# A delta-rule level's first product: two chunks on the whole array instead of one in each column half

## The chip, the cores and the metric

One Trainium2 chip, eight cores, one program on all of them. Each core computes 128 of the 1024 tokens and is given the frame of tokens up to its own; no core waits for another. The metric is the device time in microseconds (us) of the slowest core, lower is better.

## What is computed

A decoder block on 1024 tokens of width 1024, in fp32. The part that matters here is the gated DeltaNet branch, with 8 heads of 128 and chunks of 64 in the reference:

```python
L = jnp.where(strict, jnp.einsum('bhncd,bhnsd->bhncs', k_beta, k) * decay, 0.0)
rhs = jnp.concatenate([v_beta, k_beta * jnp.exp(g)[..., None]], axis=-1)
sol = lax.linalg.triangular_solve(L, rhs, left_side=True, lower=True, unit_diagonal=True)
...
def step(S, xs):
    v_new = u_i - jnp.einsum('bhcd,bhde->bhce', w_i, S)
    ...
```

Beside it stand a stick-breaking attention over 8 heads, gated merging, an output projection and a ConvFFN.

## The kernel before, in words

The kernel works with chunks of 128 tokens (`TB` = 8 chunks in the frame). For each head it needs the inverse of a unit lower triangular matrix of 128 x 128 in each chunk. DVE inverts the diagonal blocks of 8 x 8 by elimination (up to line 733, tile `Y`), and then four levels, 3 to 6, double the block size from 8 to 128. A level has two products on PE:

- the first product P (line 537): for each chunk `n`, the 64 columns of the masked matrix `C` (tiles `C0`, `C1`, made by POOL at line 777) that belong to the upper half of each pair of blocks, against the 64 columns of the current inverse (`Y` or `Y2`) that belong to the lower half. The contraction runs over 128 partitions, the result has 64 x 64 elements. An even chunk goes to partitions 0 to 63 of PSUM bank `dbank[0]`, an odd one to partitions 64 to 127, so each has one column half of the PE array: `placed(n)` gives the half and the column block.
- four transposes of the other half of the inverse (line 540) into `dbank[1]`, two chunks in each.
- ACT copies P into the tile `R` (line 576, the helper `out`), as the two diagonal blocks of 64 x 64 of a 128 x 128 matrix for two chunks. The blocks off the diagonal stay zero from a memset at the start. DVE copies the transposes into `X` (line 742).
- the second product (line 546): four products of 128 x 128, `X` against `R`, whose result DVE subtracts into the next inverse (line 747).

After the levels the chunks follow one another with the state `S` (lines 551, 557, 567).

Each engine has its own program, in the order of slots that a head walks through (`pe_attn`, `pe_delta`, `pe_project` for slot t, then t + 1). Slots 12 to 19 hold the levels, two slots each: the first with P and the transposes, the second with the second product. `PARTS_IN_SLOT` puts two parts of the next head's projection into each of these slots, six products of 128 x 512 (line 325, fp32r, in three terms) that keep PE at work while ACT and DVE copy. The next head's three own units (line 289, fp32, weights `wo` by DMA) come in slot 11. For head 7 there is no next head; gate units (line 289) fill its slots, and their weights share the DMA with those of the later stages.

Semaphores order the engines. PE's part of a level waits for the inverse of the level before (DVE), for `C` (POOL) and for ACT's copy of the kept half; ACT waits for P, DVE for the transposes, and the second product for both copies:

```python
if part == 1:
    pe.wait_ge(delta_act, step(h, D_ACT, f"P{level}"))
    pe.wait_ge(delta_vec, step(h, D_DVE, f"X{level}"))
```

Of the kernel before, what the change touches and what calls it, by code (L numbers as in the profile page):

```python
# [14 lines left out]
P = 128  # L15
# [101 lines left out]
def step(h, table, name):  # L117

    return h * len(table) + table[name]


def build(nc, x_t, norm1, w_frame, w_own, w_ab, conv, a_log, dt_bias, dn_norm, w_tail, norm2,
          ffn_conv, norm_f, out):
    KB, T = x_t.shape[1], x_t.shape[2]
    D = KB * P
    TB = T // P
# [12 lines left out]
    with whole:  # L139
# [24 lines left out]
        Cs, Ys = [C0, C1], [Y, Y2]  # L164
# [40 lines left out]
        dbank = [psum[:, 6, :], psum[:, 7, :]]  # L205
# [22 lines left out]
        def chunk(n):  # L228
            return slice(n * P, (n + 1) * P)
# [212 lines left out]

        def first(n):
            return slice(n * P // 2, (n + 1) * P // 2)

        def second(n):
            return slice(T // 2 + n * P // 2, T // 2 + (n + 1) * P // 2)

        def to_next(tile, level, r, dst):

            s = 1 << level
            if level == LEVELS - 1:
                return tile.rearrange("p (n i) -> p n i", i=s), dst.rearrange("p (n r i) -> p n r i", r=2, i=s)[:, :, r, :]
            return (tile.rearrange("p (g q i) -> p g q i", q=2, i=s),
                    dst.rearrange("p (q g r i) -> p g q r i", q=2, r=2, i=s)[:, :, :, r, :])

        def placed(n):

            return slice(n % 2 * P // 2, (n % 2 + 1) * P // 2), n // 2

        def level_at(t):
            if LEVEL_SLOT <= t < CHUNK_SLOT:
                return FIRST_LEVEL + (t - LEVEL_SLOT) // 2, (t - LEVEL_SLOT) % 2
            return None, None
# [8 lines left out]
        def pe_delta(pe, h, t):  # L475
# [37 lines left out]
            if t == 7:  # L513
                for i in (0, 1):
                    pe.wait_ge(delta_vec, step(h, D_DVE, f"D{i}"))
                    for q in range(4):
                        mm = pe.matmul(z_pair[i][:, chunk(q)], ck[:, chunk(4 * i + q)], ck[:, chunk(4 * i + q)],
                                       start=True, stop=True)
                    mm.then_inc(delta_products, 1)
            if t == 8:  # L520
                for n, cols in OWN_COLS.items():
                    mm = pe.matmul(dbank[0][:, 2 * P + cols.start:2 * P + cols.stop], ck[:, chunk(n)], nq[:, cols],
                                   start=True, stop=True)
                mm.then_inc(delta_products, 1)
            level, part = level_at(t)
            if part == 0:
                pe.wait_ge(delta_vec, step(h, D_DVE, f"Y{level - 1}" if level > FIRST_LEVEL else "y"))
                pe.wait_ge(delta_pool, step(h, D_POOL, f"C{level}"))
                if level > FIRST_LEVEL:
                    pe.wait_ge(delta_act, step(h, D_ACT, f"K{level - 1}"))  # L530
                else:
                    pe.wait_ge(delta_vec, step(h, D_DVE, "at"))
                    pe.wait_ge(delta_act, step(h, D_ACT, "eg"))
                y = Ys[(level - 1) % 2]
                for n in range(TB):
                    rows_, q = placed(n)
                    mm = pe.matmul(dbank[0][rows_, first(q)], Cs[level % 2][:, first(n)], y[:, second(n)], start=True, stop=True)  # L537
                mm.then_inc(delta_products, 1)
                for q in range(TB // 2):
                    tr = pe.transpose(dbank[1][:, chunk(q)], y[:, chunk(q)], identf[:, :])  # L540
                tr.then_inc(delta_products, 1)
# [3 lines that stand above are left out]
                for q in range(TB // 2):  # L545
                    mm = pe.matmul(dbank[1][:, chunk(q)], X[:, chunk(q)], R[:, chunk(q)], start=True, stop=True)  # L546
                mm.then_inc(delta_products, 1)
            n, part = chunk_at(t)
            if part == 0:
                pe.wait_ge(delta_vec, step(h, D_DVE, f"s{n - 1}" if n else "s_init"))  # L550
                pe.matmul(dbank[1][:, chunk(0)], ck[:, chunk(n)], S[:, :], start=True,  # L551
                          stop=True).then_inc(delta_products, 1)
            if part == 1:
                pe.wait_ge(delta_vec, step(h, D_DVE, f"r{n}"))
                if n == 0:
                    pe.wait_ge(delta_act, step(h, D_ACT, f"K{LEVELS - 1}"))
                pe.matmul(dbank[1][:, chunk(1)], Y[:, chunk(n)], rr[:, :], start=True,  # L557
                          stop=True).then_inc(delta_products, 1)
            if part == 2:
                pe.wait_ge(delta_act, step(h, D_ACT, f"vn{n}"))  # L560
                if n in OWN_COLS:
# [3 lines left out]
                    mm = pe.matmul(dbank[0][:, cols], vnew[:, :], decT[:, cols], start=False, stop=True)  # L565
                if n < TB - 1:
                    mm = pe.matmul(dbank[1][:, chunk(2)], kd[:, chunk(n)], vnew[:, :], start=True, stop=True)  # L567
                mm.then_inc(delta_products, 1)
            if t == NORM_SLOT + 1:
                pe.wait_ge(delta_act, step(h, D_ACT, "sqo"))  # L570
                pe.matmul(dbank[1][:, 0:OWN], ones[:, :], osq[:, :], start=True,
                          stop=True).then_inc(delta_products, 1)

        def act_delta(act, h, t):
            def out(dst, src, func=ACT.Copy, **kw):
                return act.activation(dst, src, func, **kw)  # L576

            def col(table, n):
                return tab[:, h, table, n:n + 1]

            if t == 0:
                act.wait_ge(delta_products, step(h, D_PE, "k1"))
                for n in range(TB):
                    last = out(X[:, chunk(n)], side_bank[n // 4][:, chunk(n % 4)], ACT.Square, accum_out=sums[:, 1, n:n + 1])
                last.then_inc(delta_act, 1)
                act.wait_ge(delta_act, step(h, D_ACT, "sqk"))
                out(logs[:, 1, :], sums[:, 1, :], ACT.Ln, bias=eps[:, :]).then_inc(delta_act, 1)
            if t == 1:
                act.wait_ge(delta_products, step(h, D_PE, "q"))
                for n in (0, 1):  # L590
                    last = out(eg[:, chunk(n)], dbank[0][:, chunk(n)], ACT.Square, accum_out=sums[:, 0, n:n + 1])
                last.then_inc(delta_act, 1)
                act.wait_ge(delta_act, step(h, D_ACT, "sqq"))
                out(logs[:, 0, 0:2], sums[:, 0, 0:2], ACT.Ln, bias=eps_q[:, :], scale=float(P)).then_inc(delta_act, 1)
                act.wait_ge(delta_act, step(h, D_ACT, "lnk"))
                out(inv[:, :], logs[:, 1, :], ACT.Exp, scale=-0.5).then_inc(delta_act, 1)
            if t == 3:
                out(ck[:, :], nk[:, :]).then_inc(delta_act, 1)
                act.wait_ge(delta_vec, step(h, D_DVE, "nb"))
                for i in (0, 1):  # L600
                    for q in range(4):
                        n = 4 * i + q
                        last = out(kd[:, chunk(n)], side_bank[i][:, chunk(q)], scale=col(EGL, n))
                    last.then_inc(delta_act, 1)
            if t == 5:
                act.wait_ge(delta_products, step(h, D_PE, "gq"))
                out(eg[:, O0:2 * P], dbank[1][:, O0:2 * P], ACT.Exp).then_inc(delta_act, 1)
                act.wait_ge(delta_vec, step(h, D_DVE, "D1"))
                out(dec, dec, ACT.Exp, scale=-1.0).then_inc(delta_act, 1)
            if t == 6:  # L610
                act.wait_ge(delta_vec, step(h, D_DVE, "T"))
                out(decT[:, O0:2 * P], decT[:, O0:2 * P], ACT.Exp).then_inc(delta_act, 1)
                for i in (0, 1):
                    act.wait_ge(delta_products, step(h, D_PE, f"v{i}"))
                    for q in range(4):
                        n = 4 * i + q
                        last = out(vb[:, chunk(n)], side_bank[i][:, chunk(q)], scale=col(BETA, n))
                    last.then_inc(delta_act, 1)
            level, part = level_at(t)
            if part == 0:  # L620
                act.wait_ge(delta_products, step(h, D_PE, f"P{level}"))
                for g in (0, 1):
                    rows_ = placed(g)[0]
                    last = out(R[rows_, :].rearrange("p (q g i) -> p q g i", g=2, i=P // 2)[:, :, g, :],
                               dbank[0][rows_, 0:T // 4].rearrange("p (q i) -> p q i", i=P // 2))
                last.then_inc(delta_act, 1)

                kept, there = to_next(Ys[(level - 1) % 2][:, 0:T // 2], level, 0, Ys[level % 2])
                out(there, kept).then_inc(delta_act, 1)
            n, part = chunk_at(t)  # L630
            if part == 1:
                act.wait_ge(delta_products, step(h, D_PE, f"vn{n}"))
                out(vnew[:, :], dbank[1][:, chunk(1)]).then_inc(delta_act, 1)
            if t == NORM_SLOT:
                act.wait_ge(delta_products, step(h, D_PE, f"ds{TB - 1}"))
                out(osq[:, :], dbank[0][:, O0:2 * P], ACT.Square).then_inc(delta_act, 1)
            if t == NORM_SLOT + 1:
                act.wait_ge(delta_products, step(h, D_PE, "ss"))
                out(orow[:, :], dbank[1][:, 0:OWN], ACT.Ln, bias=eps[:, :], scale=1.0 / P).then_inc(delta_act, 1)
                act.wait_ge(delta_act, step(h, D_ACT, "lno"))  # L640
                out(orow[:, :], orow[:, :], ACT.Exp, scale=-0.5).then_inc(delta_act, 1)
# [1035 lines left out]
```

## Time and profile before

| | |
|---|---|
| runs shown, us | 929.04 and 961.51, median 945.28 |
| the profiled execution, us | 930.58 |
| its span on core 6, the slowest, us | 928.6 |
| spans of the eight cores, us | 913.5 to 928.6 |
| PE busy (weight loads: PEld) | 95% (80%) of the span |
| DVE, ACT, POOL busy | 59%, 40%, 29% |
| mean of the granted PE clock, core 6 | 0.939 |

In the profile, PE is the matrix engine and PEld its weight load, which can run beside a product; DVE, ACT and POOL are the vector, scalar and general engines, SP issues the DMAs. Products are pipelined, so they are best read by their starts: a product of 0.27 us may be followed by the next one 0.11 us later. The granted clock is the share of full speed that PE was given, 1.00 being 2.4 GHz.

### The profile page before, as it was taken

Reading aid. Unit: us, or ns where it says so; the run is one execution under the profiler, and the core shown is the slowest. Engines: PE = TensorE matmul, PEld = TensorE weight load, DVE = VectorE, ACT = ScalarE, POOL = GpSimd, SP = SyncE. Lnnn points to the kernel's source line nnn. Section 1 sums busy time; section 2 is a strip of 40 time slices with the busy share of each in tenths; the row PEclk is TensorE's granted clock in tenths of the full one; section 3 lists DMA queues with packets and bytes.
Section 4 is the critical chain, followed back from the end, with each engine's and each line's share of the span. In section 5 each row is a group of like instructions: output and inputs, shape, how many; then the busy total and the mean of one; then the engine's idle time right before and its main releaser. Section 6 shows DMA issues by size and latency. Waiting matters only on the chain. (4 is left out here: it accounts for less than half of the span.)

```text
span 928.6 us, 14738 instructions; the slowest of 8 cores (913.5 to 928.6 us)
## 1 busy us (share of the span) xinstructions
PE 879.2 (95%) x5648; PEld 745.1 (80%) x5648; DVE 549.0 (59%) x1294; ACT 371.1 (40%) x887; POOL 264.9 (29%) x228
## 2 busy tenths in 40 slices
PE   5899999999999999999999999999979999999997
PEld 3568877887787788778868877877868999999996
DVE  6273767478476737847673774767354222666665
ACT  6236352724444372434437243443723200422222
POOL 3632233124222313322241332224020000444442
PEclk9898999999999999999999999999989988888887
DMA  8303210030021003002100300210058277677771
GB/s 254 114 2 132 69 49 24 24 91 24 24 88 49 23 24 91 24 23 81 57 24 24 91 24 24 71 43 1 1 170 261 77 250 242 228 272 271 265 278 71
DMA packets 21845, 91.85 MB, mean 99 GB/s; under 512 B 3088, under 2 KB 4368, under 8 KB 16016
## 3 DMA queue, kind: packets, MB, share of 16 engines
q1 hardware_dynamic: 21776, 90.92, 30.1%
q8 instruction: 45, 0.74, 0.3%
q14 instruction: 24, 0.20, 0.1%
HBM read 90.38 MB, written 0.52 MB: 98 GB/s over the span
## 5 line engine op out<-in xcount | busy, mean ns | idle before, releaser
L325 PE MATMUL psum<-n_hi,w_hi 128*128 128x512 f32 x512 | 232.9, 455 | 15.1 <-DVE n_lo L1232 10.8
L325 PE MATMUL psum<-n_hi,w_lo 128*128 128x512 f32 x512 | 204.2, 399 | 0.0
L325 PE MATMUL psum<-n_lo,w_hi 128*128 128x512 f32 x512 | 203.7, 398 | 0.0
L325 PEld LDWEIGHTS psum<-n_hi,w_hi 128*128 128x128 f32 x512 | 98.7, 193 | 30.9 <-issue 16.1
L325 PEld LDWEIGHTS psum<-n_hi,w_lo 128*128 128x128 f32 x512 | 97.4, 190 | 23.0
L325 PEld LDWEIGHTS psum<-n_lo,w_hi 128*128 128x128 f32 x512 | 98.9, 193 | 13.0 <-issue 2.8
L267 POOL TENSOR_TENSOR w_lo<-w_raw,w_hi 128x1024 fp32r<-128x1024 f32 x31 | 74.6, 2407 | 95.9 <-ACT w_hi L261 95.9
L777 POOL TENSOR_TENSOR scratch<-scratch,level_mask 128x512 f32<-128x512 f32 x32 | 38.1, 1202 | 210.2 <-PE psum L537 111.1
L1441 PEld LDWEIGHTS psum<-scratch,ring 128*128 128x128 f32 x704 | 96.5, 219 | 1.7
L1441 PE MATMUL psum<-scratch,ring 128*128 128x130 f32 x704 | 96.9, 305 | 0.0
L289 PE MATMUL psum<-n_own,wo 128*128 128x130 f32 (+1 forms) x640 | 86.8, 294 | 7.1 <-PEq L949 5.1
L289 PEld LDWEIGHTS psum<-n_own,wo 128*128 128x128 f32 x640 | 83.5, 208 | 9.0 <-DVE nsk L393 5.5
L576 ACT ACTIVATE R<-psum 64x256 f32<-64x256 f32 x64 | 24.2, 378 | 137.3 <-PE psum L537 136.9
L576 ACT ACTIVATE vnew<-psum 128x128 f32<-128x128 f32 x64 | 17.8, 278 | 125.4 <-PE psum L557 125.2
L1428 POOL TENSOR_TENSOR w_lo<-ring,w_hi 128x1024 fp32r<-128x1024 f32 x15 | 35.3, 2353 | 87.6 <-ACT w_hi L1526 87.6
L1591 DVE SCALAR_TENSOR_TENSOR scratch<-scratch,taps 128x128 f32<-128x128 f32 x88 | 53.2, 605 | 3.4 <-DVE scratch L1587 0.3
L302 DVE SCALAR_TENSOR_TENSOR nv<-pre,cwt,nv 128x512 f32<-128x512 f32 x48 | 47.0, 980 | 0.1
L757 DVE SCALAR_TENSOR_TENSOR S<-S,tab,psum 128x128 f32<-128x128 f32 x56 | 19.2, 343 | 42.1 <-PE psum L567 42.1
L302 DVE SCALAR_TENSOR_TENSOR nk<-pre,cwt,nk 128x512 f32<-128x512 f32 x48 | 42.8, 892 | 0.4
L433 POOL TENSOR_TENSOR nv<-nv,sig 128x512 f32<-128x512 f32 x16 | 21.0, 1312 | 74.8 <-ACT sig L341 74.8
L576 ACT ACT_TABLE_LOAD x32 | 41.1, 1283 | 0.6
L753 DVE SCALAR_TENSOR_TENSOR rr<-psum,tab,scratch 128x128 f32<-128x128 f32 x64 | 22.2, 348 | 31.5 <-PE psum L551 31.5
(268 smaller groups left out, 1574.6 us busy)
## 6 DMA issues: line engine op xcount, KB each, us to landing
ring<-w_tail SPq DMA_DIRECT2D x45, 1024.0 KB, 6.2
wo<-w_own SPq DMA_DIRECT2D x40, 512.0 KB, 4.8
w_raw<-w_frame SPq DMA_DIRECT2D x32, 512.0 KB, 3.6
scratch<-x_t SPq DMA_DIRECT2D x16, 256.0 KB, 8.6
x_own<-x_t SPq DMA_DIRECT2D x1, 520.0 KB, 12.6
nfw<-norm_f SPq DMA_DIRECT2D x1, 512.0 KB, 3.8
out<-scratch SPq DMA_DIRECT2D x2, 256.0 KB, 2.1
taps<-ffn_conv SPq DMA_DIRECT2D x1, 66.0 KB, 3.8
```

The source lines that it names most:

```text
L267: pool.tensor_tensor(w_lo[U % 2][:, :, :], w_raw[U % 2][:, :, :], w_hi[U % 2][:, :, :].bitcast(F32), ALU.subtract).then_inc(lo_split, 1)
L289: mm = pe.matmul(own_bank(O, width), wo[O % OWN_RING][:, k, :], act_rows[:, k, QOWN - width:QOWN], start=(k == 0), stop=(k == KB - 1))
L302: v.scalar_tensor_tensor(out=y, in0=x, scalar=w[:, DN_TAPS - 1 - j:DN_TAPS - j], in1=y, op0=ALU.mult, op1=ALU.add).then_inc(taps, 1)
L325: mm = pe.matmul(gemm_bank[half], w[U % 2][:, k, :], a[:, k, halves(half)], start=(k == 0 and j == 0), stop=(k == KB - 1 and j == 2))
L433: pool.tensor_tensor(y[:, halves(half)], y[:, halves(half)], sig[:, halves(half)], ALU.mult).then_inc(silus, 1)
L576: return act.activation(dst, src, func, **kw)
L753: v.scalar_tensor_tensor(out=rr[:, :], in0=dbank[1][:, chunk(0)], scalar=col(NBEG, n), in1=vb[:, chunk(n)], op0=ALU.mult, op1=ALU.add).the ...
L757: v.scalar_tensor_tensor(out=S[:, :], in0=S[:, :], scalar=col(EGLAST, n), in1=dbank[1][:, chunk(2)], op0=ALU.mult, op1=ALU.add).then_inc(d ...
L777: pool.tensor_tensor(Cs[level % 2][:, 0:T // 2].rearrange("p (n b s) -> p n b s", n=TB, b=nb), dec.rearrange("p (n b r s) -> p n b r s", n ...
L1428: pool.tensor_tensor(d_lo[f % DOWN_RING][:, :, :], landed(pool, down_unit(f)), d_hi[f % DOWN_RING][:, :, :].bitcast(F32), ALU.subtract).th ...
L1441: mm = pe.matmul(tail_bank(q)[:, 0:OWN], w[:, k, :], src[:, k, :], start=(k == 0), stop=(k == KB - 1))
L1591: v.scalar_tensor_tensor(out=cv[i], in0=upre[i][:, HALO - j:OWN - j], scalar=w[:, 2 - j:3 - j], in1=cv[i], op0=ALU.mult, op1=ALU.add).then ...
```

## The change

The loop over eight chunks becomes a loop over four pairs of chunks. The stationary operand has the 128 columns of two chunks, and so has the moving one, so a product gives a 128 x 128 result on the whole array. Its two diagonal blocks of 64 x 64 are the two products of before; the blocks off the diagonal pair one chunk's `C` with the other's inverse and are not read. `dbank[0]` is now written in all of its 512 columns, and ACT's two copies read from each partition half the blocks that belong to it. What the copies write is the same. The helpers `first` and `second` are gone, so later lines are numbered 6 lower.

```diff
-                for n in range(TB):
-                    rows_, q = placed(n)
-                    mm = pe.matmul(dbank[0][rows_, first(q)], Cs[level % 2][:, first(n)], y[:, second(n)], start=True, stop=True)
+                for q in range(TB // 2):
+                    mm = pe.matmul(dbank[0][:, chunk(q)], Cs[level % 2][:, chunk(q)], y[:, T // 2 + q * P:T // 2 + (q + 1) * P],
+                                   start=True, stop=True)
                 mm.then_inc(delta_products, 1)
...
                 for g in (0, 1):
                     rows_ = placed(g)[0]
                     last = out(R[rows_, :].rearrange("p (q g i) -> p q g i", g=2, i=P // 2)[:, :, g, :],
-                               dbank[0][rows_, 0:T // 4].rearrange("p (q i) -> p q i", i=P // 2))
+                               dbank[0][rows_, :].rearrange("p (q g i) -> p q g i", g=2, i=P // 2)[:, :, g, :])
```

PE's order around level 4 of the first head, before (`scratch` holds the matrices of the levels, `n_hi`, `n_lo`, `w_hi` and `w_lo` are the projection's operands; a row names the output's shape and a count):

```order
299 L325 MATMUL psum<-n_hi,w_lo 128x512
300 L537 MATMUL psum<-scratch 64x64 x8
301 L540 MATMUL psum<-identf,scratch 128x128 x4
302 L325 MATMUL psum<-n_hi,w_hi 128x512
303 L325 MATMUL psum<-n_lo,w_hi 128x512
```

The same place after:

```order
299 L325 MATMUL psum<-n_hi,w_lo 128x512
300 L530 MATMUL psum<-scratch 128x128 x4
301 L534 MATMUL psum<-identf,scratch 128x128 x4
302 L325 MATMUL psum<-n_hi,w_hi 128x512
303 L325 MATMUL psum<-n_lo,w_hi 128x512
```

Eight products in two column halves have become four on the whole array; nothing moves past them.

PE's order at levels 3 and 4 of the last head, before, where gate products (`wo`) stand in place of the projection (`nsv` is the attention's v, transposed there):

```order
2024 L289 MATMUL psum<-n_own,wo 128x130 x32
2025 L537 MATMUL psum<-scratch 64x64 x8
2026 L540 MATMUL psum<-identf,scratch 128x128 x4
2027 L289 MATMUL psum<-n_own,wo 128x130 x3
2028 L793 MATMUL psum<-identf,nsv 128x128 x8
2029 L546 MATMUL psum<-R,scratch 128x128 x4
```

And after:

```order
2024 L289 MATMUL psum<-n_own,wo 128x130 x32
2025 L530 MATMUL psum<-scratch 128x128 x4
2026 L534 MATMUL psum<-identf,scratch 128x128 x4
2027 L289 MATMUL psum<-n_own,wo 128x130 x3
2028 L787 MATMUL psum<-identf,nsv 128x128 x8
2029 L540 MATMUL psum<-R,scratch 128x128 x4
```

Again only the one row differs. The orders of DVE, ACT, POOL and SP are the same in both kernels.

## Rows read from the trace of the kernel before

**Rows 1.** Spans of the cores and their mean granted clock.
```profile
core 0: 913.5 us, clock 0.961
...
core 6: 928.6 us, clock 0.939
```

**Rows 2.** The page: busy time of the engines, and the chain by engine.
```profile
PE 879.2 (95%) x5648; PEld 745.1 (80%) x5648; DVE 549.0 (59%) x1294; ACT 371.1 (40%) x887; POOL 264.9 (29%) x228
...
PE 24%; DMA 2%; DVE 0%; ACT 0%; issue 0%; DVEq 0%; ACTq 0%
```

**Rows 3.** Busy time by stretch, core 6: length, engines (instructions), clock, DMA, GB/s.
```profile
238.00:319.00 81.00, 78.23 (x504) 64.07 (x503) 52.52 (x126) 36.76 (x93) 22.67 (x17) 0.99 0.15 46
```

**Rows 4.** Line 537: durations (min/median/max), and what ended PE's idle time before it.
```profile
L537 PE MATMUL psum<-scratch x512: 222/222/290, 115.1 to 702.3; 128*64 128x64 f32 x171
...
  DVE scratch L733: 11.6, 16
...
  DVE scratch L747: 0.9, 3
```

**Rows 5.** Timeline, first head, levels 3 and 4: start, length, engine, line [idle before].
```profile
117.82 1.04 PE L793 MATMUL psum<-identf,nsv 128*128 128x128 f32 x8
...
118.69 1.06 PE L546 MATMUL psum<-R,scratch 128*128 128x128 f32 x8
...
119.50 0.48 PE L325 MATMUL psum<-n_hi,w_hi 128*128 128x512 f32 x1
...
120.76 0.40 PE L325 MATMUL psum<-n_hi,w_lo 128*128 128x512 f32 x1
...
121.09 0.69 PE L537 MATMUL psum<-scratch 128*64 128x64 f32 x16
...
121.70 0.66 PE L540 MATMUL psum<-identf,scratch 128*128 128x128 f32 x4
121.82 0.77 ACT L576 ACTIVATE R<-psum 64x256 f32<-64x256 f32 x2 [2.28 <-PE psum L537]
121.87 1.17 POOL L777 TENSOR_TENSOR scratch<-scratch,level_mask 128x512 f32<-128x512 f32 x1 [4.73 <-PE psum L537]
...
122.11 0.47 PE L325 MATMUL psum<-n_hi,w_hi 128*128 128x512 f32 x1
...
122.40 0.69 DVE L742 COPY scratch<-psum 128x512 f32<-128x512 f32 x1 [1.26 <-PE psum L540]
...
123.35 0.40 PE L325 MATMUL psum<-n_hi,w_lo 128*128 128x512 f32 x1
...
123.59 1.05 PE L546 MATMUL psum<-R,scratch 128*128 128x128 f32 x8
```

**Rows 6.** Timeline of PE, first head, level 3.
```profile
115.11 0.76 PE L537 MATMUL psum<-scratch 128*64 128x64 f32 x16 [0.62 <-DVE scratch L733]
115.81 0.75 PE L540 MATMUL psum<-identf,scratch 128*128 128x128 f32 x4
116.29 0.52 PE L325 MATMUL psum<-n_hi,w_hi 128*128 128x512 f32 x1
```

**Rows 7.** Stretches of core 6 as in rows 3: level 3, and levels 4 to 6.
```profile
113.00:116.30 3.30, 2.68 (x33) 2.38 (x31) 3.20 (x9) 0.37 (x1) 0.33 (x1) 0.81 0.73 196
116.30:136.00 19.70, 19.70 (x150) 16.12 (x149) 12.86 (x22) 9.14 (x17) 5.69 (x4) 1.00 0.15 54
```

**Rows 8.** Timeline of PE, last head, levels 3 and 4.
```profile
690.07 0.94 PE L289 MATMUL psum<-n_own,wo 128*128 128x130 f32 x6 [0.27 <-DMA wo<-w_own]
...
693.55 0.69 PE L537 MATMUL psum<-scratch 128*64 128x64 f32 x16
694.17 0.66 PE L540 MATMUL psum<-identf,scratch 128*128 128x128 f32 x4
694.66 1.44 PE L289 MATMUL psum<-n_own,wo 128*128 128x130 f32 x8
```

**Rows 9.** Waits of PE in 680 to 745 us: us in total, times, longest.
```profile
PE psum L289 <- DMA wo<-w_own: 1.9, 2, 1.7
```

More of the change, by code:

```diff
@@ L440, in pool_project @@
                 pool.tensor_tensor(ng[h % 2][:, :], ng[h % 2][:, :], sig_o[:, :], ALU.mult).then_inc(silus, 1)
[L445 to L449, printed above, removed]
         def to_next(tile, level, r, dst):
```

## The prediction

> **What bounds the kernel now.** I read the spans of the cores first: the eight cores run the same program in 913.5 to 928.6 us, and core 6 is the slowest [rows 1]. The kernel's time for that execution is 930.58 us, 2.0 us more than core 6's span. Of the two other runs shown, one took 929.04 and one 961.51 us, and 945.28 is their middle; the profiled execution stands beside the lower one, so I sum against 930.58.
>
> Next the page's busy times and its chain: PE is busy 95% of the span, and PE also makes up nearly all of the chain that ended last (24% of the span against 2% for DMA, all others 0%) [rows 2]. Then the busy time by stretch: one whole head in the middle of the kernel, 238 to 319 us, has PE busy 78.23 of 81 us [rows 3]. So a head is a queue of PE work in program order with few holes, and a longer group of products there pushes all that follows.
>
> Then the line that changes, the first product P of a level (L537). It has 512 instructions in the trace, twice the 256 products of the code (8 heads, 4 levels, 8 chunks): an fp32 product runs as two passes. PE stood idle ahead of it for DVE's block inverse (L733) 16 times, counting the weight load and the product of each of 8 heads: that is level 3. Ahead of 3 others it waited for DVE's L747; the rest follow PE work directly [rows 4]. There are 21 of those, levels 4 to 6 of heads 0 to 6, and they look alike; one stands in rows 5.
>
> **The change, part by part.** PE gets 4 products of 128 x 128 for 8 of 64 x 64 output. The moving columns are the same in number (8 x 64 and 4 x 128), and so is the contraction over 128 partitions. What changes is that a column half of the array worked on one chunk beside the other half, and now both halves work on two chunks, computing two off-diagonal blocks that nobody reads.
>
> *Levels 4 to 6, heads 0 to 6.* Before, in rows 5: the last projection product starts at 120.76, P's 16 passes at 121.09, the four transposes at 121.70, the next projection product at 122.11. That is 0.33 + 0.61 + 0.41 = 1.35 us. Two things are to be seen. First, the pairs overlap: 16 passes of 64 columns started within 0.61 us, 38 ns each. For 128 columns on the whole array the nearest rows are the transposes of L793 (8 from 117.82 to 118.69, 109 ns each) and the products of L546 (8 passes from 118.69 to 119.50, 101 ns each, the last one cut short by the projection behind it). Half of 109 is 55 ns, so 38 ns for half as many columns means two halves at work together. Second, entering and leaving the half-array form costs something: from the last projection product to P there are 0.33 us, but only 0.24 us to L546 in the whole-array form (123.35 to 123.59).
>
> After, I replace P by 8 passes of the whole array. The 16 instructions of L793 and L546 together take 119.50 - 117.82 = 1.68 us and end in front of the same projection product. Twelve (8 passes of P, 4 transposes) take 1.68 - 4 x 0.109 = 1.24 us. With a lead-in of 0.24 the stretch is 1.48 us against 1.35: +0.13 us. Over 21 levels, 21 x 0.134 = **+2.8 us**.
>
> A rule of the Trainium skill is weighed here: *TensorEngine Tiling (Array Packing)*, "Key Properties", says that a change of the tiling mode drains the engine. The 0.33 against 0.24 us agrees [rows 5]; by that rule alone, with nothing lost in streaming, the level would get shorter by those 0.09 us and the drain behind P. The same list says that different tiles run weight loads and products in parallel, and that speaks against the change; the 38 ns per pass agree with it. By the first alone the sum would be a gain, by both it is the small loss above.
>
> *Level 3, heads 0 to 6.* Here PE has just run the 24 own products, and the granted clock of core 6 is 0.81 (between the 1.2 and the 2.4 GHz level) in 113 to 116.3 us, and 1.00 (the 2.4 GHz level) from there to 136 us [rows 7]. P starts when DVE is done, so the drain ahead of it lies in a wait already and saves nothing. P and the transposes take 116.29 - 115.11 = 1.18 us [rows 6]. The transposes take 0.48 us there and 0.41 in rows 5, a factor of 1.17; 1.24 x 1.17 = 1.46 us after, +0.28 us each, 7 x 0.28 = **+1.9 us**.
>
> *Head 7* fills its gaps with gate products (L289). P and the transposes take 694.66 - 693.55 = 1.11 us [rows 8]; twelve at 109 ns are 1.31, +0.20 us on three levels, **+0.6 us**. Its level 3 runs into a wait for a gate weight of 0.27 us (690.07), which covers its 0.20.
>
> *Edits at nothing.* ACT's copy into R now reads blocks of 64 with gaps of 64; its two copies moved 64 x 256 each in 0.77 us together. They end at 122.59, while DVE's copy of the transposes, which the second product waits for as well, ends at 122.40 + 0.69 = 123.09 [rows 5]. P ends about 0.2 us later relative to those transposes, so 0.3 us of cover is left; beyond that each us of ACT costs PE one. POOL's mask for the level after next (1.17 us from 121.87) starts as much later, with a level in between. DVE, ACT, POOL and SP get no instruction more or less, and no wait is added.
>
> Sum: 2.8 + 1.9 + 0.6 = 5.3 us, **930.58 + 5.3 = 935.9, say 936 us** (+0.6%).
>
> *Bounds of the one cost not shown*, a whole-array pass of P in its place. Low: if a pass cost no more than two half passes in a row, 2 x 38 = 77 ns, P takes 0.61 instead of 0.87; levels 4 to 6 then gain 0.13 each, level 3 0.03, head 7 0.06: 3.1 us in all, 927.5. High: if every pass went at the slower rate of level 3 (109 x 1.17 = 128 ns, 0.15 us more per P) levels 4 to 6 cost 0.28, head 7 0.35: 5.9 + 1.9 + 1.1 = 8.9 us, 939.5. I take 109 ns, the two nearest rows in the same stage and clock.
>
> **The rivals.** *A, the forecast*: streaming of the two halves is lost, drains are won back, PE hands the rest on: 936 us.
>
> *B, drains decide.* If the halves only took turns and most of P's 0.61 us is change-over, the low bound holds: 927.5 us. For it speaks the 0.09 us of the lead-in; against it that 16 passes at 55 ns would be 0.88 us even with no change-over.
>
> *C, the delay is swallowed*: 930.6 us. PE waits for DVE at level 3 of each head. For it: 11.6 us stand against that line in both queues [rows 4]. Against it: the wait is ahead of the products that grow, and what DVE does for the next head's wait starts from PE products of that head. Head 7's other wait for a gate weight (1.9 us in two) could cover its 0.6 [rows 9].
>
> *D, the slow side: the clock.* P now keeps both halves at work for twice as long. Behind the own products core 6's granted clock was 0.81 [rows 7]. If the levels behind them stayed at 0.81, the 19.7 us of 116.3 to 136 would take 24.3, 4.6 us a head, 32 us in seven heads: 968 us. It decides from three heads on (14 us plus the 5.3 pass 2%). Against it: L793 and L546 put 16 whole-array instructions in a row there, and the stretch had 1.00.
>
> That the change isn't what it says is excluded: the order shows 4 products of 128 x 128 in each place, and nothing else.
>
> **How the numbers follow.** A 0.74, B 0.10, C 0.08, D 0.06; 0.02 for a gain over 2% by something I don't see. The range runs from B (927) to 947, which D would reach if it held in between two and three heads (935.9 + 2.4 x 4.6), so it holds A with its bounds, B and C. 2% is about what a measurement here tells from no change: 18.6 us. A, B and C lie within it: faster 0.02, same 0.92, slower 0.06.
>
> **What would show it.** In the changed profile: 256 instructions of P, 108 to 112 ns apart; from P's start to the transposes about 0.87 us instead of 0.61; a lead-in of 0.24 instead of 0.33; the level at 1.48 instead of 1.35 us; the projection products between them as before. A P of 0.7 us or less would be B. A head as long as before with longer levels would be C. A granted clock under 1.00 between the levels would be D. If the second product began to wait for ACT's copy, my cover was wrong.

## The result and the profile after

The changed kernel takes 934.37 us in the middle of eleven runs (933.38 to 935.5), the kernel before 928.89 in the middle of ten. The ratio is 1.0061, with a 95% interval of 1.0049 to 1.0072: slower by 0.6%, within the 2% of no change. The 945.28 us that stood as the time before was the middle of two executions, of which the one at 961.51 was disturbed, 3.5% above the other; such executions are left out of the ratios, and of the times of the experiments below. The profiled execution after has a span of 933.5 us on core 6 and took 935.5; the one before had 928.6 and 930.58 [rows 1].

The page after, the engines' busy times, against [rows 2]:

```profile
PE 883.8 (95%) x5392; PEld 757.1 (81%) x5392; DVE 549.9 (59%) x1294; ACT 371.9 (40%) x887; POOL 266.1 (29%) x228
```

PE has 256 instructions fewer and is busy 4.6 us more (883.8 - 879.2). The other engines do what they did. The changed line by itself, against [rows 4]; its name is L530 now:

```profile
L530 PE MATMUL psum<-scratch x256: 270/275/421, 115.2 to 710.1; 128*128 128x128 f32 x128
...
  DVE scratch L727: 13.2, 16
```

The 512 passes have become 256, and one item of the list of the kernel before is gone: its weight load stood idle for 7.7 us in 21 places with no shown reason ("issue"), ahead of the column-half form in levels 4 to 6. Now the weight load goes straight on from the projection.

The timeline of level 4 in the first head, against [rows 5]:

```profile
121.27 0.39 PE L325 MATMUL psum<-n_hi,w_lo 128*128 128x512 f32 x1
121.50 1.05 PE L530 MATMUL psum<-scratch 128*128 128x128 f32 x8
122.39 0.60 PE L534 MATMUL psum<-identf,scratch 128*128 128x128 f32 x4
122.74 0.48 PE L325 MATMUL psum<-n_hi,w_hi 128*128 128x512 f32 x1
```

Read by starts: lead-in 0.23 us (0.33 before), P 0.89 (0.61 before), transposes 0.35 (0.41 before), together 1.47 against 1.35. Both ways that the forecast named are there: the streaming is longer, the change-overs are gone. What ACT and DVE do behind it:

```profile
122.59 0.77 ACT L570 ACTIVATE R<-psum 64x256 f32<-64x256 f32 x2 [2.54 <-PE psum L530]
...
123.03 0.69 DVE L736 COPY scratch<-psum 128x512 f32<-128x512 f32 x1 [1.38 <-PE psum L534]
...
124.22 1.05 PE L540 MATMUL psum<-R,scratch 128*128 128x128 f32 x8
```

ACT's strided read takes the same 0.77 us and ends at 123.36, DVE's copy at 123.72. The second product starts 0.23 us behind the last projection product, as it would without any wait, so the cover held.

Level 3 of the same head, against [rows 6], and the stretches with their granted clock, against [rows 7]:

```profile
115.16 1.36 PE L530 MATMUL psum<-scratch 128*128 128x128 f32 x8 [0.67 <-DVE scratch L727]
116.34 0.70 PE L534 MATMUL psum<-identf,scratch 128*128 128x128 f32 x4
116.78 0.53 PE L325 MATMUL psum<-n_hi,w_hi 128*128 128x512 f32 x1
```

```profile
113.00:116.80 3.80, 3.13 (x25) 2.92 (x23) 3.67 (x11) 0.25 (x1) 0.20 (x1) 0.81 0.77 179
116.80:137.00 20.20, 20.20 (x126) 17.54 (x125) 12.53 (x20) 9.28 (x17) 5.81 (x4) 0.99 0.14 48
```

P and the transposes take 1.62 us here against 1.18: +0.44, where 0.28 had been forecast. The granted clock is nearly the one of before: 0.81 in the stretch of level 3, 0.99 against 1.00 in the levels behind it. (PE's instruction counts in brackets are lower by the 8 and the 24 passes of P that fell away.)

The last head, against [rows 8]:

```profile
694.40 1.16 PE L530 MATMUL psum<-scratch 128*128 128x128 f32 x8 [0.33 <-DVE scratch L727]
...
696.37 0.94 PE L289 MATMUL psum<-n_own,wo 128*128 128x130 f32 x6 [0.37 <-DMA wo<-w_own]
...
699.85 1.16 PE L530 MATMUL psum<-scratch 128*128 128x128 f32 x8
...
701.28 0.61 PE L289 MATMUL psum<-n_own,wo 128*128 128x130 f32 x4
```

P and the transposes of level 4 take 701.28 - 699.85 = 1.43 us against 1.11. And one row of the kernel before that was not shown, the same place of its last head:

```profile
688.53 0.69 PE L537 MATMUL psum<-scratch 128*64 128x64 f32 x16 [0.34 <-DVE scratch L733]
```

From the first head's level 3 to the last one's there are 694.40 - 115.16 = 579.24 us after and 688.53 - 115.11 = 573.42 before: 5.8 us more in seven heads, 0.83 each. From there to the end it is 933.5 - 694.4 = 239.1 after and 928.6 - 688.5 = 240.1 before. So on core 6 the seven heads cost more than the whole change does, and the part behind gives 1 us back although its four levels are longer by 0.3 us each. Only the first of the two is alike on all cores of these two executions: there the seven heads are longer by 4.4 to 5.8 us, while the part behind them changes by anything from -3.3 (core 5) to +7.4 us (core 2).

### The profile page after: what moved, and what is told of

Read it like the earlier page. It is cut to its first block and busy times, and to the rows that moved or that the text cites. A ratio compares the mean times of both kernels' runs of the same rounds, so it can differ in the third digit from the quotient of the medians.

```text
span 933.5 us, 14226 instructions; the slowest of 8 cores (922.1 to 933.5 us)
## 1 busy us (share of the span) xinstructions
PE 883.8 (95%) x5392; PEld 757.1 (81%) x5392; DVE 549.9 (59%) x1294; ACT 371.9 (40%) x887; POOL 266.1 (29%) x228
## 5 line engine op out<-in xcount | busy, mean ns | idle before, releaser
L741 DVE TENSOR_TENSOR scratch<-scratch,psum 128x512 f32<-128x512 f32 x32 | 22.0, 687 | 34.4 <-PE psum L540 34.4
L530 PEld LDWEIGHTS psum<-scratch 128*128 128x128 f32 x256 | 33.8, 197 | 10.2 <-DVE scratch L727 7.4
## 6 DMA issues: line engine op xcount, KB each, us to landing
x_own<-x_t SPq DMA_DIRECT2D x1, 520.0 KB, 14.5
```

Source lines behind the costliest of these rows:

```text
L530: mm = pe.matmul(dbank[0][:, chunk(q)], Cs[level % 2][:, chunk(q)], y[:, T // 2 + q * P:T // 2 + (q + 1) * P], start=True, stop=True)
L741: v.tensor_tensor(there, old, change, ALU.subtract).then_inc(delta_vec, 1)
```

## Experiments

Theory S: two chunks side by side in the column halves stream at almost twice the rate; the whole-array form loses that, wins back the change-overs, and pays for a first weight load where PE comes out of a wait. Rivals: most of P was change-over and the halves took turns (B), the difference is spread evenly or lies elsewhere (E), the clock (D), head 7 is swallowed by other waits (W). Chips differ in their level (the kernel before took 900 to 922 us on those used here), so each ratio is to the kernel before on the same chip.

**What one more P costs.** Two runs price the products without the change-overs, each by issuing the products of P twice with the same values.

```diff
-                for n in range(TB):
+                for n in 2 * list(range(TB)):
```

> The kernel before with all of P's products issued twice (same values). This prices the products without the change-overs: theory S has 8 more pairs at 58 ns, 0.47 us a level, +15 us in 32 levels (ratio 1.016). Rival B (most of the 0.61 us is change-over): half of that or less.

```diff
-                for q in range(TB // 2):
+                for q in 2 * list(range(TB // 2)):
```

> The changed kernel with all of P's products issued twice (same values). Theory S: 8 more passes at 111 ns, 0.89 us a level, +28 us over the changed kernel, ratio to the kernel before about 1.037. Rival B: the same addition as for the column halves.

Measured: column halves 934.29 us, ratio 1.0148 (1.013 to 1.0165), +13.9 us; whole array 956.13 us, ratio 1.0385 (1.0367 to 1.0403), +35.7 us, of which the change itself is 0.6% or 5.6. Timeline of core 0, level 4, of the halves issued twice:

```profile
116.28 1.15 PE L537 MATMUL psum<-scratch 128*64 128x64 f32 x32
117.36 0.66 PE L540 MATMUL psum<-identf,scratch 128*128 128x128 f32 x4
```

and of the whole array issued twice:

```profile
116.04 1.95 PE L530 MATMUL psum<-scratch 128*128 128x128 f32 x16
117.82 0.60 PE L534 MATMUL psum<-identf,scratch 128*128 128x128 f32 x4
```

P goes from 0.61 to 1.08 us in the one, from 0.89 to 1.78 in the other. Sixteen more half passes cost 0.47 us, about 58 ns a pair; eight more whole passes cost 0.89, 111 ns each. So the streaming loses 0.42 us a level, and of P's 0.61 us before, 0.47 was streaming and 0.14 change-over. B falls.

**Two halves at work together.**

```diff
-                    mm = pe.matmul(dbank[0][rows_, first(q)], Cs[level % 2][:, first(n)], y[:, second(n)], start=True, stop=True)
+                    mm = pe.matmul(dbank[0][0:P // 2, first(n)], Cs[level % 2][:, first(n)], y[:, second(n)], start=True, stop=True)
```

(and ACT reads partitions 0 to 63 for both diagonal blocks.)

> The kernel before, but all eight chunks of P in the same column half (partitions 0 to 63 of the bank), so that no two can run side by side; the same 16 passes of 64 columns. Theory S: passes are 55 to 60 ns apart instead of pairs every 58, P goes from 0.61 to about 1.08 us, +0.47 us x 32 = 15 us, ratio about 1.016. Rival B (the halves took turns before, and most of P was change-over): nothing changes, ratio 1.000.

Measured: 935.31 us, ratio 1.0127 (1.0096 to 1.0157). Timeline of core 0, level 4:

```profile
115.99 1.15 PE L537 MATMUL psum<-scratch 128*64 128x64 f32 x16
117.07 0.66 PE L540 MATMUL psum<-identf,scratch 128*128 128x128 f32 x4
```

P takes 1.08 us for the same 16 passes, as expected of theory S and as in the run with twice the work in both halves. The total, 11.7 us, is less than the 15 expected, and its interval ends at 14.5; the heads show the price nearly in full, with 83.06 us from one to the next on core 0 against 81.23 before (this distance is read below), 0.46 us a level.

**The change-over.** One more product of 64 moving columns between P and the transposes of the changed kernel, once in a column half, once on the whole array; it writes a part of P again with the same values.

```diff
+                mm = pe.matmul(dbank[0][0:P // 2, 0:P // 2], Cs[level % 2][:, 0:P // 2], y[:, T // 2:T // 2 + P // 2], start=True, stop=True)
```

> The changed kernel with one more 64 x 64 product in column half 0 between P and the transposes, which writes one block of P again with the same values: two passes and two change-overs a level. Theory S: change-overs cost about 0.09 us in and 0.1 to 0.15 out, the passes 0.06 each: a level of 1.48 us becomes 1.75 to 1.85, +9 to +12 us against the changed kernel, ratio to the kernel before 1.015 to 1.019. Without a cost of change-overs: two passes of 0.06, +3.8 us, ratio 1.010.

```diff
+                mm = pe.matmul(dbank[0][:, 0:P // 2], Cs[level % 2][:, 0:P], y[:, T // 2:T // 2 + P // 2], start=True, stop=True)
```

> Control for the run with one more column-half product: the changed kernel with one more product of 64 moving columns between P and the transposes, but on the whole array, so without change-overs. Theory S: two passes of 0.06 to 0.11 us, a level of 1.48 us becomes 1.60 to 1.70, against 1.89 with the change-overs. If it came to 1.85 or more, the change-overs cost nothing and it is the small product itself.

Timelines of core 0, level 4; the half array:

```profile
115.85 0.39 PE L325 MATMUL psum<-n_hi,w_lo 128*128 128x512 f32 x1
116.08 1.05 PE L530 MATMUL psum<-scratch 128*128 128x128 f32 x8
117.06 0.33 PE L532 MATMUL psum<-scratch 128*64 128x64 f32 x2
...
117.73 0.48 PE L325 MATMUL psum<-n_hi,w_hi 128*128 128x512 f32 x1
```

and the whole array:

```profile
116.81 0.40 PE L325 MATMUL psum<-n_hi,w_lo 128*128 128x512 f32 x1
117.04 1.05 PE L530 MATMUL psum<-scratch 128*128 128x128 f32 x8
117.93 0.33 PE L532 MATMUL psum<-scratch 128*128 128x64 f32 x2
...
118.47 0.48 PE L325 MATMUL psum<-n_hi,w_hi 128*128 128x512 f32 x1
```

From the last projection product to the next, 117.73 - 115.85 = 1.88 us and 118.47 - 116.81 = 1.66, against 1.47 without the product. The small product costs 0.19 us on the whole array and 0.41 in a column half, 0.22 us more for the same columns, so the change-over has a price of its own. Two half passes in one half stream in 0.12 us at the 58 ns of the run above; by that, going into the half-array form and out again costs 0.41 - 0.12 = 0.29 us. This is an estimate, as the small product on the whole array costs more than its streaming, too; by the difference of the two runs it is 0.22. The 1.88 us lie a little above the 1.75 to 1.85 expected, the 1.66 within their 1.60 to 1.70. The runs took 939.49 (ratio 1.0182, 1.0139 to 1.0225) and 930.97 us (one run).

**Where in the kernel.** The whole-array form in a part of the levels:

```diff
+                if level == FIRST_LEVEL:
+                    for q in range(TB // 2): ...
+                else:
+                    for n in range(TB): ...
```

> Only level 3 takes two chunks on the whole array; levels 4 to 6 keep a chunk in each column half. Theory S (streaming of two halves is lost, change-overs are won back, and behind a wait the first weight load of the whole-array form is not hidden): level 3 (P and transposes) on the slowest core goes from 1.18 to 1.62 us as in the changed kernel, 7 x 0.44 = 3.1 us, with head 7 between 2.8 and 3.4; levels 4 to 6 stay at 1.35. Ratio about 1.0033. Rival E (the 5.5 us between the kernels are spread evenly over the 32 levels, or lie outside them): 8 of 32 levels, +1.4 us, ratio 1.0015.

and with `level > FIRST_LEVEL`:

> Only levels 4 to 6 on the whole array, level 3 in column halves. Theory S: 21 levels x 0.13 = 2.7 us in heads 0 to 6, and up to 1.0 in head 7, of which waits for gate weights may swallow a part: +2.7 to +3.7 us, ratio 1.003 to 1.004; a level lasts 1.48 us, level 3 stays at 1.18. Rival E: 24 of 32 levels, +4.1 us, ratio 1.0044. With the run of level 3 alone the two should add up to the changed kernel's 1.006.

Measured: level 3 alone 924.05 us, ratio 1.0012 (0.9996 to 1.0027); levels 4 to 6 alone 925.78, 1.0033 (1.0018 to 1.0048). By these totals S and E stay undecided: the second interval holds S's price and E's 1.0044, and the first holds E's 1.0015 and ends just short of S's 1.0033. On this chip core 6 has the slower level 3 (1.62 us) in only four of seven heads and 1.35 against 1.03 in the others, so S's price there is 4 x 0.44 + 3 x 0.32 = 2.7 us; 1.1 was measured, with up to 2.5 in the interval. The sum of both, 1.0045, is less than 1.0061 and within their intervals.

The traces decide it, by the time from one head to the next, in which head 7 and the stages behind it have no part. The rows are the first projection product behind level 3 in head 0 and in head 6, on core 0, where level 3 has a granted clock of 1.00. Before:

```profile
109.49 0.48 PE L325 MATMUL psum<-n_hi,w_hi 128*128 128x512 f32 x1
...
596.87 0.48 PE L325 MATMUL psum<-n_hi,w_hi 128*128 128x512 f32 x1
```

level 3 alone on the whole array:

```profile
110.61 0.47 PE L325 MATMUL psum<-n_hi,w_hi 128*128 128x512 f32 x1
...
599.96 0.47 PE L325 MATMUL psum<-n_hi,w_hi 128*128 128x512 f32 x1
```

levels 4 to 6 alone:

```profile
111.36 0.48 PE L325 MATMUL psum<-n_hi,w_hi 128*128 128x512 f32 x1
...
601.22 0.48 PE L325 MATMUL psum<-n_hi,w_hi 128*128 128x512 f32 x1
```

and the changed kernel:

```profile
113.04 0.48 PE L325 MATMUL psum<-n_hi,w_hi 128*128 128x512 f32 x1
...
604.88 0.48 PE L325 MATMUL psum<-n_hi,w_hi 128*128 128x512 f32 x1
```

A sixth of the distance is a head: 81.23 us before, 81.56 with level 3, 81.64 with levels 4 to 6, 81.97 with all four. That is +0.33, +0.41 and +0.74 us. S asks for 0.32 and 3 x 0.13 = 0.39; E, with an even share for each level, for a quarter and three quarters of 0.74, which is 0.19 and 0.56. So E falls, and the two parts add up.

**The same chip, with and without head 7.**

> The changed kernel once more, beside the next two on one chip. Theory S: ratio 1.005 to 1.007; a head (level 3 to level 3) 0.72 us longer than before where the clock at level 3 is 1.00, 0.83 where it is 0.81.

```diff
-                for q in range(TB // 2): ...
+                if h < HEADS - 1:
+                    for q in range(TB // 2): ...
+                else:
+                    for n in range(TB): ...
```

> The whole-array form in heads 0 to 6, the column halves in head 7. Theory S with head 7 paid in full: 4 levels x 0.32 = 1.3 us less than the changed kernel, ratio 0.0014 lower. Rival W (head 7's levels run into waits for gate weights that come anyway): the time of the changed kernel, ratios equal within 0.0007.

Measured: the changed kernel 906.36 us, ratio 1.0064 (1.0051 to 1.0076); without head 7 905.16 us, 1.0053 (1.0037 to 1.0069). The difference of 0.0011 lies between the two expectations and is smaller than either interval is wide; this doesn't settle how much of head 7's 1.3 us is swallowed. The first run settles something else. A head there takes 81.99 us on core 0, 0.74 more than the 81.25 that cores 0 to 3 of the kernel before have in the middle, where 0.72 was expected. And this chip is granted nearly the full clock:

```profile
core 4: 904.9 us, clock 0.989
```

and the levels run as on the other chips (core 4, level 3):

```profile
110.16 1.16 PE L530 MATMUL psum<-scratch 128*128 128x128 f32 x8 [1.17 <-DVE scratch L727]
111.15 0.60 PE L534 MATMUL psum<-identf,scratch 128*128 128x128 f32 x4
111.51 0.48 PE L325 MATMUL psum<-n_hi,w_hi 128*128 128x512 f32 x1
```

The ratio is the same with hardly any of the lower clock in it, so rival D, the clock, is not what makes the 0.6%. It adds to level 3 where it is low: +0.44 us there on core 6 of the first chip, +0.32 here (1.35 against 1.03).

**The first weight load.** 24 idle transposes ahead of level 3's wait.

```diff
+                if level == FIRST_LEVEL:
+                    pe.wait_ge(delta_vec, step(h, D_DVE, "at"))
+                    pe.wait_ge(delta_act, step(h, D_ACT, "eg"))
+                    for i in range(24):
+                        pe.transpose(dbank[0][:, chunk(i % 4)], ck[:, chunk(i % 4)], identf[:, :])
```

> The changed kernel with 24 idle transposes ahead of level 3's wait, so that PE comes to it after DVE is done (they replace a wait and take longer than it; the result is the same). Theory S with the weight load: P of level 3 takes 0.89 us at a clock of 1.00 instead of 0.995 (1.05 instead of 1.18 at 0.81), as in levels 4 to 6, since its first weight load goes under the product before. Rival: P of level 3 is longer for another reason (its operands, what DVE and ACT do beside it): 0.995 stays.

Timeline of core 0, level 3 (916.43 us, one run):

```profile
111.00 0.97 PEld L535 LDWEIGHTS psum<-scratch 128*128 128x128 f32 x8
111.11 1.06 PE L535 MATMUL psum<-scratch 128*128 128x128 f32 x8
112.00 0.60 PE L539 MATMUL psum<-identf,scratch 128*128 128x128 f32 x4
```

P takes 0.89 us, where the same clock gave 0.99 behind a wait (110.16 to 111.15 above). Here the first weight load begins 0.11 us ahead of the first product. Behind the wait, in the run above (core 4), it begins with it:

```profile
110.16 0.97 PEld L530 LDWEIGHTS psum<-scratch 128*128 128x128 f32 x8 [1.36 <-DVE scratch L727]
```

So the 0.10 us are the first weight load: it waits for DVE as the product does, and where PE arrives early nothing hides it. The column halves took 0.61 to 0.62 us in both places [rows 5, 8]: in level 4 of the first head their first load and first product both begin at 121.09, so it was exposed there too.

**A use of it.** In the kernel before, level 3's transposes need only the half of the inverse that DVE writes first. They can go ahead of P, into PE's wait for the other half (DVE now signals after each of its two instructions).

```diff
-                for n in range(TB): ...
-                for q in range(TB // 2):
-                    tr = pe.transpose(...)
+                for q in range(TB // 2):
+                    tr = pe.transpose(...)
+                if level == FIRST_LEVEL:
+                    pe.wait_ge(delta_vec, step(h, D_DVE, "y"))
+                for n in range(TB): ...
```

> The kernel before with the transposes ahead of P, and at level 3 waiting only for the first of the two DVE instructions that write the inverse, so that they run in PE's wait for the second. Theory S: change-overs lie around P wherever it stands, levels 4 to 6 stay at 1.33 to 1.40 us; at level 3 the 0.41 us of transposes leave the path after the wait, 8 x 0.41 = 3.3 us gained, ratio 0.9965. If the change-over from P straight into the projection costs more than from P to the transposes by 0.1 us, 21 x 0.1 = 2 us of it are lost.

and with the order turned round at level 3 alone:

> The kernel before with the transposes ahead of P at level 3 alone, where they wait only for the first of DVE's two instructions; levels 4 to 6 as before. From the run with all levels turned round: 0.41 us less after the wait in heads 0 to 6 (2.9 us) without the 0.03 us lost on each of 21 levels there. Ratio 0.9965 to 0.997. If the slower levels were not what cost that run its gain, 0.9987 again.

Measured: 899.36 us, ratio 0.9987 (0.9978 to 0.9996), and 918.47 us, 0.9988 (0.9967 to 1.0008). The first beats the kernel before by a little, the second by no more than its interval. Neither brings the 0.3% expected. Timeline of the second, core 0:

```profile
111.35 0.69 PE L544 MATMUL psum<-scratch 128*64 128x64 f32 x16
111.97 0.50 PE L325 MATMUL psum<-n_hi,w_hi 128*128 128x512 f32 x1
...
113.23 0.39 PE L325 MATMUL psum<-n_hi,w_lo 128*128 128x512 f32 x1
113.57 1.07 PE L798 MATMUL psum<-identf,nsv 128*128 128x128 f32 x8
```

After P's wait only P's 0.62 us are left, as meant. But from the first projection product to the next step (the transposes of `nsv`) there are 1.60 us, where core 0 of the kernel before has 1.48 (109.49 to 110.97), with a last gap of 0.34 instead of 0.24: of the 0.41 us that were moved, 0.12 are lost at once behind P. The heads agree. On core 0 one takes 80.94 us in the second run and 81.15 in the first, against 81.23: 0.3 us gained at level 3, of which the first run gives up 0.2 again, 0.07 on each of the levels 4 to 6. Seven times 0.3 is 2.1 us or 0.23%, within the second run's interval; its middle shows only half of it.

## Why the prediction was right or wrong

**The base.** The text forecasts +0.6% and 936 us; measured are +0.61% and 934.37. The first step that failed is "so I sum against 930.58", which let one execution stand for the kernel's level. Ten have their middle at 928.89, 1.7 us lower. And 936 lies below the 945.28 us that stood as the time before, so the number by itself said that the kernel gets faster, while the sum said +5.3 us; the text gives 936 us and +0.6% side by side and does not say which of the two holds. The measured change is +5.5 us. That the 5.3 is so near is partly luck: two terms of the sum were too small, and the delay did not reach the end in full.

**Levels 4 to 6.** The term of +0.134 us a level measured 0.13 (0.23 + 0.89 + 0.35 against 0.33 + 0.61 + 0.41) on all 21 levels. The mechanism is what the runs priced (the 38 ns per pass of the text held 0.14 us of change-over; a pair streams in 58 ns): 0.42 us of streaming lost, and 0.3 won back: 0.10 ahead of P, 0.14 in it and 0.06 in the transposes, about the 0.29 of the run with a small product in the other form.

**Level 3.** The term was mis-sized: +0.28 forecast, +0.44 measured, 3.1 us instead of 1.9 in seven heads on core 6. Two things were left out. Replacing P by twelve instructions taken from the middle of a stream lost the first weight load, 0.10 us at full clock. And the factor of 1.17 came from the transposes of before, whose 0.41 us at full clock held a change-over; without one they took 0.35 us in level 4 and 0.44 in level 3, a factor of 1.25, near the clock's 1 / 0.81 = 1.23. That the change-over goes less with the clock is a reading of these two pairs, not tested by itself.

**Head 7.** Mis-sized in the same way: +0.32 us on a level instead of +0.20, as P's weight load waits there for DVE (0.9 us in three) [rows 4]. That its level 3 would be covered by the wait for a gate weight didn't hold on core 6: the wait grew from 0.27 [rows 8] to 0.37 us.

**The end.** The text passed every delay on to the end. With the terms as measured, 2.7 + 3.1 + 1.3 = 7.1 us would have come; 5.5 did, with 4.6 to 6.7 in the interval. On core 6 the two traces show where it went. Behind head 7's levels the delay was 8.0 us (the products of `nsk` and `nsq` start at 711.63 before and 719.63 after). Then one wait for a gate weight took 1.66 us before and 0.54 after, 1.1 us given back. PE's waits for these weights:

```profile
PE psum L289 <- DMA wo<-w_own: 1.5, 3, 0.5
```

against 1.9 us in two [rows 9]. And right behind the long wait the kernel before was granted less of its clock than the changed one at the same work, the first row here being before and the second after (columns as in rows 3):

```profile
720.12:724.02 3.90, 3.90 (x19) 3.90 (x20) 0.35 (x1) 0.60 (x1) 0.00 (x0) 0.54 0.38 132
727.09:729.60 2.51, 2.51 (x20) 2.51 (x20) 0.35 (x1) 0.73 (x2) 0.00 (x0) 0.86 0.73 212
```

0.54 is near the 1.2 GHz level (0.50); that is 1.4 us more given back, 2.5 of the 3.1 us between 8.0 and the 4.9 of the spans; the remaining 0.6 stays open. Neither can be put down to the change: on core 2 the last such wait went from 0.42 to 3.45 us and on core 4 from 0.27 to 2.82. So the second step that failed is that PE hands everything on. What comes behind the seven heads moves between these two executions by more than head 7's 1.3 us, and that the total came out near the forecast is luck.

**The rivals.** B fell with the runs that priced a pass and with the eight chunks in one half. C doesn't hold for the seven heads, which are longer by what their levels are; for head 7 the runs don't decide it. E, the even spread of the experiments, fell with the times of a head. D fell with the chip that has nearly the full clock and the same ratio, and with the granted 0.99 behind level 3 in the changed kernel.

## What to carry to other kernels

A product in half of the array's columns does not leave the other half idle if a second product sits there: here pairs of 64 columns came every 58 ns where a 128-column pass took 111. Putting them together into one full product trades that rate for the change-over into and out of the half-array form, 0.22 to 0.29 us here, so by these numbers (an estimate) it pays only where a stretch has fewer than some four to six pairs of passes (0.22 / 0.053 and 0.29 / 0.053); here it had eight. And price a product from the place it will stand in: behind a wait its first weight load counts (0.10 us here), in the middle of a stream it doesn't. Where the total moves by as much as the effect, read the time of a repeated stage in the traces: a head was the same to 0.04 us on the four cores of one die, while the part behind them, from head 7's level 3 on, took 233.8 to 237.4 us there.

## What the runs showed of the hardware that was not expected

- The first pass behind a wait takes 0.10 us longer in the whole-array form (0.99 against 0.89 us for P), as the first weight load then begins with the product (110.16) and not 0.11 us ahead of it; in the column-half form P took 0.61 to 0.62 us with or without a wait.
- One small product in the other form between whole-array products cost 0.41 us against 0.19 in the same form.
